# Whole loads of the first three weight tiles, and matmuls on ones among the first products, in an encoder block on eight cores

**Profile.** The page is one execution under the profiler, slowest core; times in us unless marked ns, Lnnn a source line. Parts: engine busy times, 40 slices in busy tenths (PEclk is TensorE's granted clock), DMA queues, the critical chain, the costliest instruction groups (busy, mean ns, idle before and its releaser), DMA issues.

```text
span 424.7 us, 6103 instructions; the slowest of 8 cores (422.3 to 424.7 us)
## 1 busy us (share of the span) xinstructions
PE 412.1 (97%) x2466; PEld 405.8 (96%) x2466; DVE 224.1 (53%) x342; ACT 179.6 (42%) x269; POOL 89.7 (21%) x90
## 2 busy tenths in 40 slices
PE   6899999999999999999999999999999999999994
PEld 6789998999999999999999999999999999999993
DVE  2687979797497565545354445444543332333303
ACT  3598666755343245343333333333332333232401
POOL 0360595000298011100100110011000011101211
PEclk9999999999999999999999999999999999999999
DMA  7999999573065234453444343434343444333003
GB/s 170 321 332 328 310 327 344 183 206 93 32 180 148 90 100 152 146 148 104 145 105 144 105 145 102 147 104 145 95 128 107 129 136 136 103 122 86 2 0 148
DMA packets 20331, 64.19 MB, mean 151 GB/s; under 512 B 2384, under 2 KB 4944, under 8 KB 20176
## 3 DMA queue, kind: packets, MB, share of 16 engines
q1 hardware_dynamic: 20160, 63.80, 49.5%
q10 hardware_dynamic: 144, 0.01, 0.0%
HBM read 62.23 MB, written 1.57 MB: 150 GB/s over the span
## 4 chain that ended last, share of the span: by engine, by line
PE 87%; DMA 7%; DVE 2%; SPq 1%; ACT 1%; issue 0%; POOL 0%; POOLq 0%; DVEq 0%; ACTq 0%
PE bank L865 27%; PE bank L866 27%; PE bank L867 27%; PE bank L919 5%; DMA x_raw<-in_x 4%; DMA xt_raw<-in_xt 3%; SPq L360 1%; SPq L354 1%; PE bank L898 0%; PE bank L1028 0%; DVE xt_lo L674 0%; DVE w_lo L669 0%; DVE n_lo L817 0%; SPq L357 0%; DVE tab L701 0%
## 5 line engine op out<-in xcount | busy, mean ns | idle before, releaser
L669 DVE TENSOR_TENSOR w_lo<-w_raw,w_hi 128x1024 fp32r<-128x1024 f32 (+1 forms) x81 | 99.3, 1229 | 134.5 <-ACT w_hi L508 134.5
L508 ACT ACTIVATE w_hi<-w_raw 128x1024 fp32r<-128x1024 f32 (+1 forms) x81 | 83.8, 1037 | 88.5 <-PE bank L867 87.7
L865 PE MATMUL bank<-n_hi,w_hi 128*128 128x384 f32 x352 | 119.3, 339 | 0.2 <-DVE n_lo L817 0.2
L867 PE MATMUL bank<-n_hi,w_lo 128*128 128x384 f32 x352 | 118.9, 338 | 0.0
L866 PE MATMUL bank<-n_lo,w_hi 128*128 128x384 f32 x352 | 118.9, 338 | 0.0
L865 PEld LDWEIGHTS bank<-n_hi,w_hi 128*128 128x128 f32 x352 | 66.1, 188 | 0.7 <-DVE n_lo L817 0.5
L866 PEld LDWEIGHTS bank<-n_lo,w_hi 128*128 128x128 f32 x352 | 66.1, 188 | 0.1
L867 PEld LDWEIGHTS bank<-n_hi,w_lo 128*128 128x128 f32 x352 | 66.1, 188 | 0.0
L867 PE MATMUL bank<-h_hi,w_lo 128*128 128x384 f32 x176 | 59.5, 338 | 0.0
L865 PE MATMUL bank<-h_hi,w_hi 128*128 128x384 f32 x176 | 59.5, 338 | 0.0
L866 PE MATMUL bank<-h_lo,w_hi 128*128 128x384 f32 x176 | 59.5, 338 | 0.0
(11 more groups left out here) (136 smaller groups left out, 466.2 us busy)
## 6 DMA issues: line engine op xcount, KB each, us to landing
x_raw<-in_x SPq DMA_DIRECT2D x24, 512.0 KB, 15.3
w_raw<-in_w_gate SPq DMA_DIRECT2D x22, 512.0 KB, 3.6
w_raw<-in_w_up SPq DMA_DIRECT2D x22, 512.0 KB, 3.6
w_raw<-in_w_down SPq DMA_DIRECT2D x16, 512.0 KB, 3.6
w_raw<-in_w_out SPq DMA_DIRECT2D x8, 512.0 KB, 5.9
w_raw<-in_w_down SPq DMA_DIRECT2D x8, 384.0 KB, 3.2
w_raw<-in_w_in SPq DMA_DIRECT2D x5, 512.0 KB, 15.2
tab<-in_table SPq DMA_DIRECT2D x12, 130.0 KB, 14.8
```

The lines of the kernel that those rows point to most:

```text
L508: act.activation(w_hi[i % SPLIT][:, 0:n], w_raw[i % RAW][:, 0:n], ACT.Copy).then_inc(w_hi_done, 1)
L669: dve.tensor_tensor(w_lo[i % SPLIT][:, 0:n], w_raw[i % RAW][:, 0:n], w_hi[i % SPLIT][:, 0:n].bitcast(F32), ALU.subtract).then_inc(w_ready, 1)
L865: pe.matmul(into, hi, m_hi, start=first, stop=False)
L867: return pe.matmul(into, lo, m_hi, start=False, stop=last)
```

**Timings so far.**

| | before |
|---|---|
| median of 3 runs | 426.69 us |
| the profiled execution | 426.46 us |
| its span on the slowest core | 424.7 us |
| spans of the 8 cores | 422.3 to 424.7 us |
| TensorE matmul busy | 412.1 us (97%) |
| VectorE, ScalarE, GpSimd busy | 224.1, 179.6, 89.7 us |
| DMA | 64.19 MB, mean 151 GB/s |

**Computes.**

```python
h = rmsnorm(x, norm1_g)
z = h @ w_in
za = z[..., :A_WIDTH].reshape(b, s, A_HEADS, A_HEAD_DIM)
zb = z[..., A_WIDTH:].reshape(b, s, B_GROUPS, B_GROUP_DIM)
ya = fourier_mix(za, w_fourier).reshape(b, s, A_WIDTH)      # FFT over tokens and channels, real part, then a head's matrix
yb = pool_mix(zb, w_pool, pool_scale).reshape(b, s, B_WIDTH) # centred means over 2, 4, 8, 16 tokens, minus the token
x = x + jnp.concatenate([ya, yb], axis=-1) @ w_out
h = rmsnorm(x, norm2_g)
x = x + (jax.nn.silu(h @ w_gate) * (h @ w_up)) @ w_down
```

**Modification.**

`w_in` tiles 0 to 2 are loaded whole, one transfer of 512 KB for each, in the order tile 0, `xt` part 0, tiles 1 and 2, then the rest of `xt`. The halves' semaphores go; rounding is still done in halves, and in another order. The table `FILL` names seven places (k, g) among the first products; behind the three matmuls of such a place TensorE does 2 to 8 matmuls of 128 x 128 on `ones` into bank 7, which nothing reads, 25 in all.

```diff
--- before.py
+++ after.py
@@ -117,6 +117,7 @@
 
 
 WARM_UP = 17
+FILL = {(0, 0): 8, (0, 1): 4, (0, 2): 3, (1, 2): 2, (3, 2): 2, (5, 2): 3, (6, 2): 3}
 OWN_ON_GPSIMD, OWN_ADDED_ON_VECTOR = 3, 2
 
 
@@ -301,7 +302,6 @@
         rstd_chain = sem("rstd_chain")
         tab_scaled, chunk_used, bank_done = sem("tab_scaled"), sem("chunk_used"), sem("bank_done")
         eye_loaded = sem("eye_loaded")
-        first_loaded = [sem(f"first_loaded{i}") for i in range(HALVED)]
         first_hi_done, first_ready = sem("first_hi_done"), sem("first_ready")
         eps_made = sem("eps_made")
         roots_warm, own_squared, own_pairs = sem("roots_warm"), sem("own_squared"), sem("own_pairs")
@@ -353,23 +353,12 @@
                     ks = slice(*XT_PARTS[part])
                     sp.dma_start(xt_raw[:, ks, :], xt[:, ks, :]).then_inc(xt_loaded[part], DMA)
 
-                def load_first(i):
-                    sp.dma_start(w_raw[i][:, FIRST], source(i)[:, FIRST]).then_inc(first_loaded[i], DMA)
-
-                def load_second(i):
-                    sp.dma_start(w_raw[i][:, SECOND], source(i)[:, SECOND]).then_inc(w_loaded[i], DMA)
-
-                load_first(0)
+                load_w(0)
                 load_xt(0)
-                load_first(1)
-                load_first(2)
-                load_xt(1)
-                load_xt(2)
-                load_second(0)
-                load_xt(3)
-                load_second(1)
-                load_second(2)
-                load_xt(4)
+                load_w(1)
+                load_w(2)
+                for part in range(1, len(XT_PARTS)):
+                    load_xt(part)
                 for j in range(CHUNKS):
                     for i in W_BEFORE_CHUNK.get(j, ()):
                         load_w(i)
@@ -534,7 +523,7 @@
                                    scale=g1(f)).then_inc(s_hi_done, 1)
 
                 def round_first(i):
-                    act.wait_ge(first_loaded[i], DMA)
+                    act.wait_ge(w_loaded[i], DMA)
                     act.activation(w_hi[i][:, FIRST], w_raw[i][:, FIRST], ACT.Copy).then_inc(first_hi_done, 1)
 
                 def round_second(i):
@@ -552,15 +541,14 @@
                 round_xt(0)
                 round_first(1)
                 round_first(2)
-                for k in range(1, 4):
+                round_second(0)
+                round_xt(1)
+                round_second(1)
+                round_xt(2)
+                round_xt(3)
+                round_second(2)
+                for k in range(4, KT):
                     round_xt(k)
-                round_second(0)
-                round_xt(4)
-                round_xt(5)
-                round_second(1)
-                round_second(2)
-                round_xt(6)
-                round_xt(7)
                 for k in range(OWN_ON_GPSIMD, KT):
                     square_own(k)
                 act.wait_ge(roots_warm, 1)
@@ -721,15 +709,14 @@
                 rest_of_xt(0)
                 rest_of_first(1)
                 rest_of_first(2)
-                for k in range(1, 4):
+                rest_of_second(0)
+                rest_of_xt(1)
+                rest_of_second(1)
+                rest_of_xt(2)
+                rest_of_xt(3)
+                rest_of_second(2)
+                for k in range(4, KT):
                     rest_of_xt(k)
-                rest_of_second(0)
-                rest_of_xt(4)
-                rest_of_xt(5)
-                rest_of_second(1)
-                rest_of_second(2)
-                rest_of_xt(6)
-                rest_of_xt(7)
                 for b in range(BATCHES):
                     for i in SPLIT_W_BEFORE.get(b, ()):
                         rest_of_w(i)
@@ -892,6 +879,8 @@
                                    with_halo(xt_lo[:, k, :], g), k == 0, k == KT - 1)
                         if k == KT - 1:
                             mm.then_inc(w_used, 1)
+                        for _ in range(FILL.get((k, g), 0)):
+                            pe.matmul(bank[7][:, 0:P], ones[:, :], ones[:, :], start=True, stop=True)
 
                 pe.wait_ge(mix_loaded, 2 * DMA)
                 for part in range(2):
```

**After the run.** New time over old: 1.0079, so slower.

| | before | after |
|---|---|---|
| median | 426.59 us (6 runs) | 430.75 us (6 runs) |
| ratio to before, 95% interval | | 1.0079 [1.0057, 1.0101] |
| profiled execution, its span | 426.46, 424.7 us | 430.95, 429.2 us |
| spans of the 8 cores | 422.3 to 424.7 us | 424.9 to 429.2 us |

By the ratio the kernel is slower by 0.79%, some 3.4 us; within 2%. The medians of the table lie 4.2 us apart and the two spans 4.5 us; timed again beside the experiments, the kernel before took 427.44 and 427.25 us in the median, so the two spans may overstate the loss. Some executions of all these programs are slowed on part of their cores: the ratios leave them out, two of the experiments keep one timed execution each, and the profile of the change without its fills is of such an execution, read on a core that was not slowed.

What follows compares the result with a forecast made beforehand. TensorE was taken as the bound: fed by loads for 26 us, then hardly pausing, so a delayed start of the Fourier products delays the end. 0.6 + 5.65 - 4.0 - 0.9 = +1.35 us on 426.69: 428.0 us, range 426.6 to 430.2.

Steps and rivals of the forecast that it cites:

- The side and the class: Whole kernel: slower by 1.35 us, no change by 2%; chances 0.01 faster, 0.97 within 2%, 0.02 slower.
- wait of the Fourier products for a table: TensorE before the Fourier products: the 0.9 us wait for a scaled table, hanging on a late x chunk, is gained.
- The delay of the first product: First product, at 7.99 us before, waits for a whole tile: 0.6 us later; the added 256 KB cost about 1.2 us.
- The clock: TensorE where the fills go: granted clock already 1.00, so the fills buy nothing there.
- The cost of the fills: TensorE among the first products: 25 calls at 0.226 us, 5.65 us in program order, less 4.0 us of waits.
- The rival by which a fill costs 0.32 us and the waits stay: First products: fills cost 8.0 us, plus 0.6 us delay, 8.6 us, about 435.3 us; slower by over 2% has chance 0.02.
- The faster transfers: Loads without 2 KB rows: 1.5 MB in 4.4 instead of 7.5 us, x 2 to 3 us ahead, little use to TensorE.

**Why the prediction was right in direction and wrong in size.**

The prediction was 428.0 us, 1.35 us more than before, within 2% and with a top of the range at 430.2. Measured were 430.75 us against 426.59, a ratio of 1.0079 [1.0057, 1.0101], some 3.4 us. The side and the class were right; the median lies 0.55 us above the range, the ratio puts the time at 430.06 us, just inside its top, and the loss was two and a half to three times as large as the sum. The size failed by one term that was too small, one that was left out, and two that came out near in part for other reasons than mine.

**Main cause.** On the slowest core the first product starts later, because the first weight tile comes whole, 512 KB in place of 256 KB ahead of the first activations; TensorE's clock falls in the idle that this leaves; and the matmuls on ones (the fills), done in program order, leave no wait in which the delay could be made up. With the fills alone, on the loads in halves, the kernel took 427.57 us, ratio 1.0002 [0.9991, 1.0013]; with the first tile alone put back in halves in the changed kernel every core started its first product by 8.2 us in the profile, and the time was 429.05 us, ratio 1.0047 [1.0029, 1.0064], the rest being the two other tiles. On the slowest cores of the two traces, the loss adds up from rows:

| step, slowest core after against slowest core before | us |
|---|---|
| first product at 10.07 in place of 7.99 us | +2.08 |
| half clock behind the idle: 21.11 us from the first product to the end of the products, where cores at full clock take 19.59 | +1.52 |
| fills beyond the waits that they replace: 19.59 in place of 17.75 us from the first product to the end of the products | +1.84 |
| wait of the Fourier products for a table, gone | -0.9 |
| sum; the spans say 429.2 - 424.7 = 4.5 | +4.5 |

**The delay of the first product: the step that failed.** I put it at 0.6 us: 1.2 us for the added 256 KB, from the mean rate of one core in one stretch, halved because the first activations had to be rounded behind the weights anyway. It was 2.1 us on the slowest core. The halving had no ground, since the activations stand behind the whole tile in the same queue: ScalarE began to round the tile at 6.87 in place of 5.71 us, 1.16 us later, and then waited another 0.98 us for the activations, for which before it had not waited at all. With whole loads, in the profiled execution, four of the eight cores start their first product at 7.3 to 7.8 us and four at 9.2 to 10.1, and each pair of neighbouring cores has one of either kind. The later one moved 169 to 177 GB/s over the first 8 us, the earlier one 210 to 213. The time of the kernel is that of the later cores, so a row of one core, even of the slowest before, did not bound it. The Trainium skill's page "HBM Reference", section "Specifications (TRN2)", says that the two cores of a domain share its bandwidth. One early and one late core in each pair fits that; that the memory and not something else makes one of them late was not tried.

**The clock: a step left out.** I read the granted clock of 1.00 before the change and concluded that the fills buy nothing. I did not ask what an idle in front of them would do. On the slowest core TensorE was idle for 3.41 us behind the warm-up, and from 12 to 14 us its granted clock was 0.50, the 1.2 GHz level, so that the first eight fills took 3.27 us where other cores took 1.95. With a warm-up longer by eight calls the first product was as late, 10.50 us, the clock was 1.00 on all cores among the products, and the time was 429.81 us, ratio 1.0054 [1.0032, 1.0076]. The trace puts the clock at 1.5 us; the times put it at about 1 us, with intervals that overlap, and the first product there was 0.43 us later. The Trainium skill's page "TensorE: Matmul & The Clock Gate", in Part 1, says that the throttled state is the default and that activity releases it; the trace agrees, 0.50 behind the idle and 1.00 again by 16 us.

**The cost of the fills: near, in part by luck.** I had 5.65 us of fills less 4.0 us of waits, 1.65 us; the traces have 1.84. Leaving out ten of the fills took 2.2 us from the stretch from the first product to the end of the products, 0.22 us a call, so all 25 are worth about 5.5 us, and the products alone some 14.1 us (an estimate, 19.59 - 5.5). Before they took 17.75, so 3.7 us were lost among them. My 4.0 us is near that, but 1.44 us of it is the wait ahead of the first product, where no fill stands, and the waits listed among the products come to 2.6 us; the rest of the 3.7 stands in no listed wait, and I had no term for it. The rival by which a fill costs 0.32 us and the waits stay did not come: on the slowest core all waits among the products went. On cores at full clock the products with fills took some 19.6 us wherever the first one started, unless a weight tile was still missing. The ten fills of the later places are pure cost when the first product is late: without them the stretch took 17.4 us, and one execution took 427.70 us. My first theory after the result, that the fills are the loss by themselves, was wrong: they need the late first product to cost the slowest core anything. Nor are they idle work under whole loads: without any fill a core's clock was at 0.50 from 14 to 18 us, and the kernel took 428.49 us, in one execution.

**The faster transfers: less than forecast, and of as little use.** From 6 to 10 us the slowest core moved 294 GB/s in place of 211, but from 14 to 18 us 327 in place of 356. By 26 us it had 7.14 MB in place of 6.76, at these rates about 1.2 us ahead, where I expected 2 to 3. That the longer rows set the rate is not shown: in the kernel before, cores moved 211 to 289 GB/s from 6 to 10 us. The Fourier products' wait of 0.9 us for a table was gone, as forecast; but it was gone too with the loads in halves and the fills alone, where TensorE came to it 2.0 us later, so the faster transfers are not shown to be what removed it. TensorE then had no wait left to lose.

**What to carry to other kernels.**

Before a transfer is made larger, count the bytes that stand ahead of the first instruction that needs data, and do it for the worst core: here the time is that of the slowest of eight cores, whose first products start up to 2.8 us apart. Filler matmuls in program order fix the length of a stretch; they are free while they replace waits of the slowest core, and then every delay of the stretch's first instruction goes to the end in full. A warm-up should last until the latest core's data is there, and no longer: with 33 calls every core started late, at 10.0 to 11.3 us, and the time was 430.78 us; with 25 it was 429.81, though the intervals of the two overlap.

**What the runs showed that I had not expected.**

Whole loads split the cores by pairs: in the changed kernel, in the same kernel without fills and in that with fills behind the first tile of activations alone, each pair of neighbours has one core whose first product starts at 6.9 to 8.0 us and one at 9.2 to 10.2. Which one of the two is early changes from run to run. With the loads in halves the first products of all cores lie between 6.4 and 8.1 us.
